# A mixture-of-experts stage: the order of the expert tiles and of their weight loads

## The chip, the cores and the metric

The kernel runs on one core of a Trainium2 chip. The metric is the device time of one execution in microseconds (us); the lower the better. The median of three runs before the change is 1214.71 us.

## The reference, cut to what matters

One step of a backbone layer for 640 tokens (512 latent, 128 context) of width 1024, all in float32. A first half (modulation, projections, short convolution, differential attention, output projection) is not touched by the change. The second half is a routed mixture of experts: each token picks one of four groups and two of its four experts, and gets the weighted sum of their outputs.

```
he = silu(t @ w1[e]) * (t @ w3[e])         # w1[e], w3[e]: 1024 x 512
y  = y + combine[:, e:e+1] * (he @ w2[e])  # w2[e]: 512 x 1024, for the 16 experts
x  = x + gate2 * y
```

## The kernel before, in words

**The stage.** Which expert gets how many tokens is known only on the chip. VectorE sorts the 16 experts by their counts (`expert_order`), and the tile plan is made of ranks: `expert_at(r)` reads the expert of rank r from a register load. Rank 0 is the largest. Couple t (0 to 7) joins expert a of rank 7 - t and expert b of rank 8 + t, so that a large expert stands beside a small one. There are 8 main tiles of 128 token slots and 4 half tiles of 2 x 64 slots. Main tile t < 6 holds 96 tokens of a and 32 of b; main tiles 6 and 7 hold 128 tokens of the two largest experts alone. Half tile j holds 64 tokens of each of the b experts of couples 2j and 2j + 1. Tokens that don't fit run in a loop at the end (`more_chunks`), which is empty here.

**A tile's path.** GpSimd gathers 128 rows of h2 from DRAM (`gather`, three buffers `xg`), TensorE transposes them (`next_tokens`), ScalarE copies the transposes to SBUF (`tokens_T`), TensorE makes gate and up (`main_gate`, `main_up`, and both in one pass for 64 tokens in `half_gate_up`), ScalarE takes silu, VectorE multiplies (`hidden`, `hidden_half`), TensorE transposes the hidden rows (`hidden_T`, `half_hidden_T`), ScalarE copies them, and TensorE multiplies with the down weights (`main_down`, `half_down`) into two psum banks, the same two for every tile (`down_bank` waits for the product of the tile before). VectorE multiplies the result with the gate rows (`rows_made` into `gated`, prepared by `slot_gates`), and GpSimd adds it to `y_scratch` in DRAM by an indirect DMA with addition (`add_rows`). These adds run strictly one after another: each waits for the landing of the one before (`s_put`). A main tile of two experts needs two adds (96 and 32 rows), a half tile two (64 and 64), a tile of one expert one. The last tile isn't added in DRAM: once all adds have landed, its rows are gathered (L913), VectorE adds the tile on SBUF (L1945, L1948), and the sums are put into the outputs.

**Weights.** Each expert has three loads of 2 MB: gate, up, down. All 48 are issued on SyncE's queue in a written order (L654 to L716) into nine buffers: six for gate and up (`gu_unit`, picked by `gate_up_units`), three for down (`down_unit`, by `down_units`). SyncE waits, ahead of each load, for the count that says that its buffer is free, and everything behind waits too. Two of the buffers lie over x and over the DRAM-bound h2 rows of the stage before; so gate and up loads into x wait for `s_outx`, the landing of the stores of x2.

**Order before.** TensorE goes through couples 0 to 7: gate, up, half gate and up, transposes, down, and after every odd couple the half tile's down. In couple 7 the half tile comes first and is woven into the gate of the largest expert's tile. The adds' order is that of `out_main` and `out_half`: 0, 1, half 0, 2, 3, half 1, 4, 5, half 2, 6, half 3, 7. At the stage's start SyncE issues gate a, gate b and up a of couple 0, waits for the first gathered tokens (L687) and for the stores of x2 (L688), and then issues the rest.

Of the kernel before, what the change touches and what calls it, by code (L numbers as in the profile page):

```python
# [12 lines left out]
NT = T // P  # L13
CTX = NT - 1
KT = D // P
# [207 lines left out]
TOKEN_TILES = [col for t in range(COUPLES) for col in ((t,) if t % 2 else (t, COUPLES + t // 2))]  # L223
XG = 3


def out_main(t):

    return t + t // 2 if t + 1 < COUPLES else TILES - 1


def out_half(j):

    return 3 * j + 2 if j + 1 < QUADS else TILES - 2


def gate_up_units():

    unit = {}
    for t in range(COUPLES):  # L240
        unit[("gate", "a", t)] = unit[("gate", "b", t - 2)] if t >= 2 else 4 * t
        unit[("gate", "b", t)] = unit[("up", "b", t - 2)] if t >= 2 else 4 * t + 1
        unit[("up", "a", t)] = unit[("gate", "a", t - 1)] if t else 2
        unit[("up", "b", t)] = unit[("up", "a", t - 1)] if t else 3
    return unit


def down_units():

    unit = {("a", 0): 0, ("b", 0): 1, ("a", 1): 2, ("b", 1): 0}  # L250
    for t in range(2, COUPLES):
        first, second = (("b", "a") if t + 1 == COUPLES else ("a", "b"))
        unit[(first, t)] = unit[("a", t - 1)] if t % 2 == 0 else unit[("b", t - 2)]
        unit[(second, t)] = unit[("b", t - 2)] if t % 2 == 0 else unit[("a", t - 1)]
    return unit
# [3 lines left out]
GU_LOADS = [(part, which, t) for t in range(COUPLES)  # L259
            for part, which in ((("gate", "b"), ("gate", "a"), ("up", "b"), ("up", "a")) if t + 1 == COUPLES  # L260
                                else (("gate", "a"), ("gate", "b"), ("up", "a"), ("up", "b")))]
DOWN_LOADS = [(which, t) for t in range(COUPLES) for which in ("ba" if t + 1 == COUPLES else "ab")]
# [22 lines left out]
def build(nc, io):  # L285
# [4 lines left out]
    with ExitStack() as ctx:  # L290
# [279 lines left out]
        def _(sp):  # L570
# [100 lines left out]
            for t in range(COUPLES - 1):  # L671
                a, b = expert_at(COUPLES - 1 - t), expert_at(COUPLES + t)
                if t == 1:
                    sp.wait_ge(s_late, 1)
                if t >= 2:
                    sp.wait_ge(s_half_mm, t - 1)
                load_gate_up("gate", "a", t, a)
                if t == 0:
                    job_done(sp, "wo", 2 * NT - 1)
                load_gate_up("gate", "b", t, b)  # L680
                if t:
                    sp.wait_ge(s_gate_mm, t)
                load_gate_up("up", "a", t, a)
                if t:
                    sp.wait_ge(s_up_mm, t)
                else:
                    sp.wait_ge(s_xg[0], 16)  # L687
                    sp.wait_ge(s_outx, 16 * NT + 16)  # L688
                load_gate_up("up", "b", t, b)
                if t == 0:  # L690
                    sp.wait_ge(s_x2, 2 * NT)
                    sp.wait_ge(s_last_scaled, 1)
                elif t == 1:
                    sp.wait_ge(s_wtable, NT)
                elif t % 2:
                    sp.wait_ge(s_d, 2 * out_half(t // 2 - 1) + 2)
                elif t:
                    sp.wait_ge(s_d, 2 * out_main(t - 1) + 2)
                load_down("a", t, a)
                if t % 2:  # L700
                    sp.wait_ge(s_d, 2 * out_main(t - 1) + 2)
                elif t:
                    sp.wait_ge(s_d, 2 * out_half(t // 2 - 1) + 2)
                load_down("b", t, b)
            t = COUPLES - 1
            a, b = expert_at(0), expert_at(EXPERTS - 1)
            sp.wait_ge(s_half_mm, t - 1)
            load_gate_up("gate", "b", t, b)
            load_gate_up("gate", "a", t, a)
            sp.wait_ge(s_up_mm, t)  # L710
            load_gate_up("up", "b", t, b)
            load_gate_up("up", "a", t, a)
            sp.wait_ge(s_d, 2 * out_half(t // 2 - 1) + 2)
            load_down("b", t, b)
            sp.wait_ge(s_d, 2 * out_main(t - 1) + 2)
            load_down("a", t, a)  # L716
# [25 lines left out]
        def _(pool):  # L742
# [161 lines left out]
            for t in range(COUPLES - 1):  # L904
                add_main(t)
                gather_next(XG + 2 + out_main(t))
                if t % 2:
                    add_half(t // 2)
                    gather_next(XG + 2 + out_half(t // 2))
            add_half(QUADS - 1)  # L910
# [32 lines left out]
        def _(act):  # L943
# [241 lines left out]
            def hidden_T(n):  # L1185
                act.wait_ge(s_HT, n + 1)
                if n:
                    act.wait_ge(s_d, 2 * out_main(n - 1) + 2)
# [17 lines left out]
            tokens_T(1, half=True)  # L1206
            for t in range(COUPLES - 2):
                silu_main(t)
                silu_half(t)
                hidden_T(t)  # L1210
                tokens_T(2 + out_main(t))
                half_hidden_T(t)
                if t % 2:
                    tokens_T(2 + out_half(t // 2), half=True)
            t = COUPLES - 2
            silu_main(t)
            silu_half(t)
            hidden_T(t)
            tokens_T(TILES - 1)
            half_hidden_T(t)  # L1220
            silu_half(t + 1)
            half_hidden_T(t + 1)
            silu_main(t + 1)
            hidden_T(t + 1)
# [13 lines left out]
        def _(dve):  # L1238
# [642 lines left out]
            def hidden(t):  # L1881
                dve.wait_ge(s_up_mm, t + 1)
                dve.wait_ge(s_sg, t + 1)
                if t:
                    dve.wait_ge(s_HT, t)
# [17 lines left out]
            def slot_gates(n, tile):  # L1903
# [11 lines left out]

            hidden(0)
            hidden_half(0)
            gate_difference()
            slot_gates(0, 0)
            rows_made(0)  # L1920
            slot_gates(1, 1)
            for t in range(1, COUPLES - 1):
                hidden(t)
                hidden_half(t)
                n = out_main(t)
                rows_made(n)
                if t % 2:
                    slot_gates(n + 1, COUPLES + t // 2)
                    rows_made(n + 1)
                    slot_gates(n + 2, t + 1)  # L1930
                elif t < COUPLES - 2:
                    slot_gates(n + 1, t + 1)
            hidden_half(COUPLES - 1)
            slot_gates(TILES - 2, COUPLES + QUADS - 1)
            rows_made(TILES - 2)
            t = COUPLES - 1
            slot_gates(TILES - 1, t)
            hidden(t)
            n = TILES - 1
            dve.wait_ge(s_gate, n + 1)  # L1940
            dve.wait_ge(s_acc, 16)
            for half in range(2):
                dve.wait_ge(s_d, 2 * n + half + 1)
                part = gated[n % 2][:, 512 * half:512 * (half + 1)]
                V.tensor_tensor(part, psum[:, 3072 + 512 * half:3584 + 512 * half], part, mult).then_inc(s_prod, 1)  # L1945
                dve.wait_ge(s_prod, 2 * n + half + 1)
                rows_ = acc[:, 512 * half:512 * (half + 1)]
                last = V.tensor_tensor(rows_, rows_, part, add)  # L1948
# [24 lines left out]
        def _(pe):  # L1973
# [467 lines left out]
            def main_gate(t):  # L2441
                pe.wait_ge(s_xgT, TOKEN_TILES.index(t) + 1)
                if t:
                    pe.wait_ge(s_sg, t)
# [200 lines left out]
```

## Time and profile before

| | |
|---|---|
| median of 3 runs | 1214.71 us (1213.96 to 2465.71) |
| profiled execution, own time | 1214.03 us |
| its span in the profile | 1212.2 us |
| TensorE busy | 1162.1 us, 96% of the span |
| VectorE, ScalarE, GpSimd busy | 44%, 19%, 27% |
| DMA moved | 206.48 MB, mean 170 GB/s |
| chain that ended last | PE 90%, DMA 6%, DVE 2%, issue 1% |
| DMA, in 40 slices of 30.3 us | 9844320022200222222112214641169999999974 |

The digits of the last line are the mean busy share of the 16 DMA engines in tenths (9 is 90% or more). The expert stage takes up the last quarter of the span, from about 887 us. All times in the rows are us from the start of the span.

### The profile page before, as it was taken

The numbers are of one execution on the slowest core, as the hardware profiler recorded it, in microseconds if no ns is written. First come the engines' busy times: TensorE is split into PE (matmuls) and PEld (weight loads), VectorE is DVE, ScalarE is ACT, GpSimd is POOL, SyncE is SP. The second block draws the span as 40 slices with busy tenths as digits, with TensorE's granted clock in tenths as the row PEclk, the third lists the DMA queues.
The fourth block names the chain that finished last, engine by engine and source line by source line (L and its number), as shares of the span: only waits on it lengthen the run. The fifth ranks groups of instructions, "written<-read, shape, count | busy, mean of one in ns | idle before, by whom it ended". The sixth has DMA issues, their size and how long they took to land.

```text
span 1212.2 us, 14456 instructions
## 1 busy us (share of the span) xinstructions
PE 1162.1 (96%) x5750; PEld 711.3 (59%) x5751; DVE 537.4 (44%) x1047; ACT 226.0 (19%) x478; POOL 321.2 (27%) x269
## 2 busy tenths in 40 slices
PE   4999999999999999999999999999988999999994
PEld 1467677677777777777777777755543333333432
DVE  2463369365596675265334433535582211111121
ACT  3212247322473001100110011002111111111000
POOL 0464700277103233233433333100001021121111
PEclk9999999999999999999999999999978999999998
DMA  9844320022200222222112214641169999999974
GB/s 351 310 153 165 126 79 1 18 71 78 79 1 1 70 70 71 70 70 70 70 70 69 70 70 168 227 143 69 70 261 395 411 410 405 396 404 410 403 304 135
DMA packets 52611, 206.48 MB, mean 170 GB/s; under 512 B 3433, under 2 KB 4009, under 8 KB 46352
## 3 DMA queue, kind: packets, MB, share of 16 engines
q1 hardware_dynamic: 47120, 187.82, 40.1%
q0 software_dynamic: 4672, 15.63, 4.7%
q10 hardware_dynamic: 752, 2.11, 0.4%
q8 instruction: 46, 0.75, 0.3%
q14 instruction: 21, 0.17, 0.0%
HBM read 192.51 MB, written 16.29 MB: 172 GB/s over the span
## 4 chain that ended last, share of the span: by engine, by line
PE 90%; DMA 6%; DVE 2%; issue 1%; ACT 0%; POOL 0%; SPq 0%; POOLq 0%; DVEq 0%
PE psum L2260 35%; PE psum L2066 12%; PE psum L2436 6%; PE psum L2324 6%; PE psum L2460 4%; PE psum L2168 4%; PE psum L2044 4%; PE psum L1986 3%; PE psum L2228 3%; PE psum L2498 3%; PE psum L2512 2%; DMA weight_ring<-in_w 2%; PE psum L2438 2%; PE psum L2202 1%; DMA weight_ring<-in_w_ada 1%; PE psum L2402 1%
## 5 line engine op out<-in xcount | busy, mean ns | idle before, releaser
L2260 PE MATMUL psum<-arena,weight_ring 128*128 128x320 f32 x928 | 256.9, 432 | 0.0
L2260 PEld LDWEIGHTS psum<-arena,weight_ring 128*128 128x128 f32 x928 | 175.9, 190 | 72.7
L765 POOL TENSOR_TENSOR weight_ring<-weight_ring 128x512 f32<-128x512 f32 x80 | 105.0, 1313 | 353.8 <-DMA weight_ring<-in_w_in 202.9
L2260 PE MATMUL psum<-x,weight_ring 128*128 128x320 f32 x640 | 179.5, 432 | 0.0
L2260 PEld LDWEIGHTS psum<-x,weight_ring 128*128 128x128 f32 x640 | 121.1, 190 | 49.6
L766 POOL TENSOR_TENSOR weight_ring<-weight_ring 128x512 f32<-128x512 f32 x80 | 111.2, 1390 | 0.0
L1540 DVE TENSOR_TENSOR arena<-psum,arena 128x320 f32<-128x320 f32 x124 | 59.4, 487 | 91.9 <-PE psum L2260 91.2
L2066 PE MATMUL psum<-weight_ring,x 128*128 128x256 f32 x384 | 88.0, 380 | 0.0
L2436 PE MATMUL psum<-weight_ring,arena 128*32 128x512 f32 x512 | 78.7, 609 | 1.1 <-ACT arena L1170 1.1
L2066 PEld LDWEIGHTS psum<-weight_ring,x 128*128 128x128 f32 x384 | 71.7, 190 | 10.7 <-issue 1.1
L2324 PE MATMUL psum<-weight_ring,arena 128*128 128x512 f32 x160 | 71.8, 596 | 0.0
L2066 PE MATMUL psum<-weight_ring,arena 128*128 128x256 f32 x288 | 67.6, 381 | 0.0
L1540 DVE TENSOR_TENSOR arena<-psum,ropeC 128x320 f32<-128x320 f32 x40 | 19.6, 491 | 102.6 <-PE psum L2260 102.5
L1134 ACT ACTIVATE ropeC<-psum 128x320 f32<-128x320 f32 x28 | 12.2, 437 | 263.7 <-PE psum L2260 231.6
L2066 PEld LDWEIGHTS psum<-weight_ring,arena 128*128 128x128 f32 x288 | 53.3, 190 | 10.8 <-issue 4.3
L1090 ACT ACTIVATE arena<-psum,softmax_stats 128x640 f32<-128x640 f32 x64 | 50.5, 792 | 7.4 <-DVE softmax_stats L1465 7.4
L1465 DVE TENSOR_REDUCE softmax_stats<-psum 128x2 f32<-128x1280 f32 x32 | 47.7, 1490 | 6.7 <-PE psum L2168 6.5
L948 ACT ACTIVATE arena<-psum 128x512 f32<-128x512 f32 (+1 forms) x49 | 26.9, 552 | 123.7 <-PE psum L2081 59.7
L872 POOL DMA_INDIRECT y_scratch<-arena,slot_rows_out x11 | 19.1, 1738 | 111.6 <-DVE arena L1914 68.7
L2324 PEld LDWEIGHTS psum<-weight_ring,arena 128*128 128x128 f32 x160 | 29.3, 190 | 31.2 <-issue 31.1
L2044 PE MATMUL psum<-weight_ring,arena 128*64 128x512 f32 x192 | 44.2, 613 | 2.7 <-ACT arena L959 2.7
L2168 PE MATMUL psum<-arena 64*128 64x128 f32 (+3 forms) x256 | 46.3, 467 | 0.0
(348 smaller groups left out, 1471.4 us busy)
## 6 DMA issues: line engine op xcount, KB each, us to landing
arena<-in_w SPq DMA_DIRECT2D x22, 2048.0 KB, 18.4
weight_ring<-in_w SPq DMA_DIRECT2D x21, 2048.0 KB, 25.4
weight_ring<-in_w_in SPq DMA_DIRECT2D x16, 2048.0 KB, 8.4
arena<-in_w_ada SPq DMA_DIRECT2D x6, 2048.0 KB, 11.5
x<-in_w SPq DMA_DIRECT2D x5, 2048.0 KB, 25.5
weight_ring<-in_w_ada SPq DMA_DIRECT2D x8, 1024.0 KB, 14.3
x<-in_x_sample SPq DMA_DIRECT2D x2, 2048.0 KB, 12.2
weight_ring<-in_w_conv_out SPq DMA_DIRECT2D x2, 2048.0 KB, 7.8
```

The source lines that it names most:

```text
L765: nc.gpsimd.tensor_tensor(out[:, 0:2], a_[:, 0:2], b_[:, 0:2], op)
L766: nc.gpsimd.tensor_tensor(out[:, 2:4], a_[:, 2:4], b_[:, 2:4], op).then_inc(signal, 1)
L1090: last = A(prob[n % 2][:, c, :], S[:, KEYS * c:KEYS * (c + 1)], ACT.Exp, bias=st[:, c:c + 1], accum_out=st[:, 4 + c:5 + c])
L1465: V.reduce_max(sm[:, 8 * (n % 4):8 * (n % 4) + 2], S2, axis=AX, negate=True).then_inc(s_max, 1)
L1540: return V.tensor_tensor(out, product_psum(q, name), value, add)
L2044: last = mm(ps[LANE * half:LANE * (half + 1), 0:512], hT[:, k, HALF * half:HALF * half + LANE], w, start=(k == 0), stop=(k == KT - 1))
L2066: last = mm(ps[:, 0:256], x_[:, k, :], w_[:, k, :], start=(k == 0), stop=(k == 3))
L2168: last = mm(psum[:, base + KEYS * c + lo:base + KEYS * c + hi], q, kT[64 * c:64 * (c + 1), h, key:key + hi - lo], start=True, stop=True)
L2260: last = mm(product_psum(q, name), w[:, k, :], src[:, k, :], start=(k == 0), stop=(k == 3))
L2324: last = mm(ps[:, 0:512], mixT[:, k, P * i:P * (i + 1)], w[:, k, :], start=(k == 0), stop=(k == KT - 1))
L2436: last = mm(out[rows_, :], xgT[:, k, rows_], (b if lane == 3 else a)[:, k, :], start=(k == 0), stop=(k == KT - 1))
L2460: mm(half_psum[gate:gate + LANE, :], tokens, gate_w[:, k, :], start=(k == 0), stop=(k == KT - 1))
```

## The change: what it does

The tile of the second largest expert (main tile 6, `FIRST`), which has no b half, runs ahead of couple 0. Its loads are the first three, down included. At the end the half tile's part of the smallest but one expert (b of couple 6) runs before the down of couple 5, half tile 2's down ahead of it, and then the smallest expert and the largest (`LAST`). So the order of the outputs is 6, 0, 1, half 0, 2, 3, half 1, 4, half 2, 5, half 3, 7. The wait of SyncE for the first gathered tokens is gone; waits for `s_outx`, for the late modulation (`s_late`), for the h2 stores (`s_h2out`) and for the weight table stand where the new buffers need them. Two small steps of TensorE (the late rows' transpose and the row table's shift) move ahead of the first tokens, and VectorE multiplies both halves of the last tile before it waits for the gathered rows.

```
+FIRST, LAST = COUPLES - 2, COUPLES - 1
+MAINS = [FIRST] + list(range(WHOLE)) + [LAST]
+TOKEN_TILES = [FIRST, 0, COUPLES, 1, 2, COUPLES + 1, 3, 4, COUPLES + 2, 5, LAST, COUPLES + 3]
+OUT_TILES = [FIRST, 0, 1, COUPLES, 2, 3, COUPLES + 1, 4, COUPLES + 2, 5, COUPLES + 3, LAST]
...
+GU_LOADS = ([("gate", "a", FIRST), ("up", "a", FIRST)]
+            + [(part, which, t) for t in range(WHOLE) for part in ("gate", "up") for which in "ab"]
+            + [(part, which, t) for which, t in (("b", FIRST), ("b", LAST), ("a", LAST)) for part in ("gate", "up")])
+DOWN_LOADS = [("a", FIRST)] + [(which, t) for t in range(WHOLE) for which in "ab"] + [("b", FIRST), ("b", LAST), ("a", LAST)]
...
@@ SyncE
+            first = expert_at(LAST - FIRST)
+            load_gate_up("gate", "a", FIRST, first)
+            job_done(sp, "wo", 2 * NT - 1)
+            load_gate_up("up", "a", FIRST, first)
+            sp.wait_ge(s_x2, 2 * NT)
+            sp.wait_ge(s_last_scaled, 1)
+            load_down("a", FIRST, first)
+            for t in range(WHOLE):
+                a, b = expert_at(LAST - t), expert_at(COUPLES + t)
                 if t == 1:
-                    sp.wait_ge(s_late, 1)
-                if t >= 2:
+                    sp.wait_ge(s_gate_mm, before(FIRST) + 1)
+                elif t:
                     sp.wait_ge(s_half_mm, t - 1)
                 load_gate_up("gate", "a", t, a)
                 if t == 0:
-                    job_done(sp, "wo", 2 * NT - 1)
+                    sp.wait_ge(s_outx, 16 * NT + 16)
+                elif t == 1:
+                    sp.wait_ge(s_up_mm, before(FIRST) + 1)
                 load_gate_up("gate", "b", t, b)
-                if t:
-                    sp.wait_ge(s_gate_mm, t)
+                if t == 0:
+                    sp.wait_ge(s_late, 1)
+                else:
+                    sp.wait_ge(s_gate_mm, before(t - 1) + 1)
                 load_gate_up("up", "a", t, a)
                 if t:
-                    sp.wait_ge(s_up_mm, t)
-                else:
-                    sp.wait_ge(s_xg[0], 16)
-                    sp.wait_ge(s_outx, 16 * NT + 16)
+                    sp.wait_ge(s_up_mm, before(t - 1) + 1)
                 load_gate_up("up", "b", t, b)
...
+                load_down("a", t, a)
+                if t == 0:
                     sp.wait_ge(s_wtable, NT)
...
+            t = WHOLE - 1
+            sp.wait_ge(s_half_mm, t)
+            load_gate_up("gate", "b", FIRST, small)
+            load_gate_up("up", "b", FIRST, small)
+            sp.wait_ge(s_gate_mm, before(t) + 1)
+            load_gate_up("gate", "b", LAST, b)
+            sp.wait_ge(s_up_mm, before(t) + 1)
+            load_gate_up("up", "b", LAST, b)
+            sp.wait_ge(s_half_mm, t + 1)
+            load_gate_up("gate", "a", LAST, a)
+            load_gate_up("up", "a", LAST, a)
+            sp.wait_ge(s_d, 2 * out_half(t // 2) + 2)
+            load_down("b", FIRST, small)
+            sp.wait_ge(s_d, 2 * out_main(t) + 2)
+            load_down("b", LAST, b)
+            load_down("a", LAST, a)
...
@@ TensorE
+            weight_table(range(2))
+            next_tokens(0)
+            main_gate(FIRST)
+            weight_table(range(2, NT))
+            main_up(FIRST)
             next_tokens(1)
+            hidden_T(FIRST)
+            main_gate(0)
             pe.wait_ge(s_late_copied, 1)
             pe.wait_ge(s_shifted, 1)
+            main_down(FIRST)
+            next_tokens(2)
+            for t in range(WHOLE):
+                if t:
+                    main_gate(t)
                 main_up(t)
                 half_gate_up(t)
                 hidden_T(t)
+                next_tokens(3 + t + t // 2)
                 half_hidden_T(t)
+                if t + 1 < WHOLE:
+                    main_down(t)
+                    if t % 2:
+                        next_tokens(5 + 3 * (t // 2))
+                        half_down(t // 2)
+            t = WHOLE - 1
+            next_tokens(5 + 3 * (t // 2))
+            half_gate_up(FIRST)
+            half_down(t // 2)
+            half_hidden_T(FIRST)
+            main_down(t)
+            half_gate_up(LAST)
...
+            main_part(LAST, "gate", gate_psum, range(0, 2))
+            half_hidden_T(LAST)
+            main_part(LAST, "gate", gate_psum, range(2, 3))
             half_down(QUADS - 1)
+            main_part(LAST, "gate", gate_psum, range(3, KT)).then_inc(s_gate_mm, 1)
+            main_up(LAST)
+            hidden_T(LAST)
+            main_down(LAST)
...
@@ VectorE
+            hidden(FIRST)
             hidden(0)
             hidden_half(0)
             gate_difference()
+            slot_gates(0)
             rows_made(0)
```

## Rows read from the trace of the kernel before

**Rows 1.** Chain of waits, expert stage: start us, us, what.
```profile
1072.00 25.82 DMA weight_ring<-in_w
...
1105.02 0.57 PE psum L2460
1112.04 0.68 PE psum L2470 x4
...
1114.24 7.00 PE psum L2498 x64
1121.24 1.09 PE psum L2402 x8
...
1129.35 13.93 PE psum L2438 x32
```

**Rows 2.** Issues at 1004.28, 1072.43, 1159.59: engine, operation, count, KB, us to landing.
```profile
arena<-in_w SPq DMA_DIRECT2D x1, 2048.0 KB, 28.1
...
arena<-in_w SPq DMA_DIRECT2D x1, 2048.0 KB, 32.2
...
arena<-in_w SPq DMA_DIRECT2D x1, 2048.0 KB, 17.9
```

**Rows 3.** Waits, 900 us to the end: total us, times, longest us.
```profile
PE psum L2436 <- DMA weight_ring<-in_w: 2.9, 1, 2.9
```

**Rows 4.** Chain of waits, start of the expert stage.
```profile
895.69 11.29 DMA h_scratch<-arena
...
907.82 4.32 DMA arena<-h_scratch,slot_tokens
...
914.19 1.03 ACT arena L1170
915.27 8.98 PE psum L2436 x64
```

**Rows 5.** SyncE's own waits, 850 us to the end.
```profile
SPq L688 <- DMA y_scratch<-x: 20.3, 1, 20.3
...
SPq L659 <- DMA arena<-h_scratch,slot_tokens: 2.8, 1, 2.8
```

**Rows 6.** Stretch: us; PE, PEld, DVE, ACT, POOL busy; PEclk; DMA share; GB/s.
```profile
908.00:912.00 4.00, 2.41 (x8) 1.92 (x7) 2.49 (x10) 0.00 (x0) 2.78 (x3) 0.50 0.62 182
```

**Rows 7.** Gathers: the seven from 960 to 1140; the one issued at 936.24.
```profile
DMA to landing us min/median/max: 11.9/13.6/14.2
...
arena<-h_scratch,slot_tokens POOLq DMA_INDIRECT x1, 27.4
```

**Rows 8.** VectorE in order of time, couple 0.
```profile
943.35 0.74 DVE L1894 SCALAR_TENSOR_TENSOR slot_one_hots<-psum,ropeC,ropeS 64x512 f32<-64x512 f32 x1 [6.81 <-ACT ropeS L1183]
950.49 1.23 DVE L1877 TENSOR_TENSOR arena<-arena 128x1024 f32<-128x1024 f32 x1 [6.40 <-DMA arena<-rows_scratch]
...
953.07 1.29 DVE L1914 TENSOR_TENSOR arena<-psum,arena 128x512 f32<-128x512 f32 x2
```

**Rows 9.** GpSimd in order of time, the adds of tiles 5, half 2, 6, half 3.
```profile
1122.78 1.74 POOL L872 DMA_INDIRECT y_scratch<-arena,slot_rows_out x1 [14.55 <-DVE arena L1914]
1134.93 1.32 POOL L872 DMA_INDIRECT y_scratch<-arena,slot_rows_b x1 [10.41 <-DMA y_scratch<-arena,slot_rows_out]
1142.90 1.77 POOL L872 DMA_INDIRECT y_scratch<-arena,slot_rows_out x1 [6.65 <-DMA y_scratch<-arena,slot_rows_b]
1154.07 1.41 POOL L872 DMA_INDIRECT y_scratch<-arena,slot_rows_q x1 [9.40 <-DMA y_scratch<-arena,slot_rows_out]
1164.24 1.57 POOL L872 DMA_INDIRECT y_scratch<-arena,slot_rows_out x1 [8.76 <-DMA y_scratch<-arena,slot_rows_q]
1180.40 1.73 POOL L872 DMA_INDIRECT y_scratch<-arena,slot_rows_out x1 [14.59 <-DVE arena L1914]
1186.28 1.42 POOL L872 DMA_INDIRECT y_scratch<-arena,slot_rows_q x1 [4.15 <-DMA y_scratch<-arena,slot_rows_out]
```

**Rows 10.** Chain of waits, the end.
```profile
1191.12 11.10 DMA x<-y_scratch,slot_rows_out
```

More of the change, by code:

```diff
@@ L232, in out_half @@
 def out_half(j):
-    return 3 * j + 2 if j + 1 < QUADS else TILES - 2
+    return OUT_TILES.index(COUPLES + j)
 def gate_up_units():
[L239 to L244, printed above, removed]
+    unit = {("gate", "a", FIRST): 0, ("up", "a", FIRST): 1, ("gate", "a", 0): 2, ("gate", "b", 0): 3, ("up", "a", 0): 4, ("up", "b", 0): 5}
@@ L245, in gate_up_units @@
+    unit[("gate", "a", LAST)], unit[("up", "a", LAST)] = unit[("gate", "b", t)], unit[("up", "b", t)]
     return unit
 def down_units():
[L250 to L254, printed above, removed]
+    unit = {("a", FIRST): 0, ("a", 0): 1, ("b", 0): 2, ("a", 1): 0, ("b", 1): 1}
@@ L255, in down_units @@
+    for t in range(2, WHOLE):
+        unit[("a", t)] = unit[("a", t - 1)] if t % 2 == 0 else unit[("b", t - 2)]
+        unit[("b", t)] = unit[("b", t - 2)] if t % 2 == 0 else unit[("a", t - 1)]
+    t = WHOLE - 1
+    unit[("b", FIRST)], unit[("b", LAST)], unit[("a", LAST)] = unit[("b", t - 1)], unit[("b", t)], unit[("a", t)]
     return unit
 GU_UNIT, DOWN_UNIT = gate_up_units(), down_units()
[L259 to L261 removed]
@@ L704, in _ @@
                 load_down("b", t, b)
[L705 to L715, printed above, removed]
@@ L902, in add_half @@
                 add_rows(out_half(j), LANE, P, idx_q[0:LANE, j:j + 1])
[L904 to L910, printed above, removed]
+            for n, tile in enumerate(OUT_TILES[:-1]):
+                if tile < COUPLES:
+                    add_main(tile)
+                else:
+                    add_half(tile - COUPLES)
+                gather_next(XG + 2 + n)
             t = COUPLES - 1
@@ L1918, in _ @@
             gate_difference()
-            slot_gates(0, 0)
+            slot_gates(0)
             rows_made(0)
[L1921 to L1940, printed above, removed]
+            slot_gates(1)
+            for t in range(WHOLE):
+                if t:
+                    hidden(t)
+                    hidden_half(t)
+                if t + 1 < WHOLE:
+                    rows_made(out_main(t))
+                    slot_gates(out_main(t) + 1)
+                    if t % 2:
+                        rows_made(out_half(t // 2))
+                        slot_gates(out_half(t // 2) + 1)
+            hidden_half(FIRST)
+            rows_made(out_half(WHOLE // 2 - 1))
+            slot_gates(out_main(WHOLE - 1))
+            rows_made(out_main(WHOLE - 1))
+            hidden_half(LAST)
+            slot_gates(out_half(QUADS - 1))
+            rows_made(out_half(QUADS - 1))
+            slot_gates(TILES - 1)
+            hidden(LAST)
+            rows_made(TILES - 1)
             dve.wait_ge(s_acc, 16)
             for half in range(2):
[L1943 to L1946, printed above, removed]
+                dve.wait_ge(s_prod, 2 * TILES - 1 + half)
                 rows_ = acc[:, 512 * half:512 * (half + 1)]
-                last = V.tensor_tensor(rows_, rows_, part, add)
+                last = V.tensor_tensor(rows_, rows_, gated[(TILES - 1) % 2][:, 512 * half:512 * (half + 1)], add)
             last.then_inc(s_y, 1)
```

137 lines of the change are left out of this document (58 added, 79 removed).

## The prediction

> **What bounds it now.** I read the page's slices first, then the chain of waits, the landing of single loads, SyncE's own waits, 4 us stretches at the start of the expert stage, and VectorE and GpSimd in order of time. The slices' DMA line has two full parts: one at the very start and the last quarter, from about 910 us to 1170 us. In that quarter the 48 expert loads of 2 MB pass through nine buffers. The chain of waits over it is TensorE almost without a break: a couple is gate and up (13.9 us), the half tile (7.0), three groups of transposes (2.2 together, the first 0.68) and down (7.0), and every second couple a token tile's transposes and a half tile's down (1.1 and 7.0) [rows 1]. So TensorE has about 34 us per couple of six loads. The 23rd load (down a of couple 3) lands at 1004.28 + 28.1 = 1032.4, the 48th at 1159.59 + 17.9 = 1177.5 [rows 2]: 25 loads in 145.1 us, 5.8 each, about 35 us per couple. The two are nearly equal. In the whole stage TensorE waits for weights once, 2.9 us [rows 3]. Whatever delays TensorE's first gate, or lengthens what follows its last adds, goes to the end; whatever only brings weights sooner is worth at most that 2.9 us.
>
> **The start.** The first gate begins at 915.27. Before it stand the store of the last tile's h2 (issued 895.69, landed 11.29 later), then the first gather (4.32), two more steps and the copy (1.03) [rows 4]. SyncE has issued three loads by 888.8 and then stands still, 20.3 us for the x2 stores and a further 2.8 for the first gather [rows 5]. Between 908 and 912 the DMA engines are only 0.62 busy [rows 6]: that is the gap in which the gather runs. The change removes the 2.8 us and puts a fourth load before the wait, but the wait for the x2 stores stays. New order on SyncE: gate and up of the second largest expert at 887, its down after the scaled h2 (about 891.5), gate of couple 0 at 892, then the x2 stores (909 to 910), then at once gate b, up a, up b and, since the h2 stores have landed too, down a. That is 8 MB offered just when the first gather is on its way, with a rest of the fourth load ahead of it. SyncE then stands before down b of couple 0, which waits for the weight table, for TensorE's first gate.
>
> What the h2 store costs: it ran among three loads for all of its 11.29 us; it runs among four, so the same 11.3, with an upper bound of 4.7 more if all the extra 2 MB is served before it (2 MB at the 5.8 us spacing, less the 1.1 us for which the stores run on after the third load). I take 0.3. The first gather: nothing slower than 4.32 if the loads don't touch it, up to 14.2 if it is as the seven later gathers, which run under a full weight stream and take 11.9, 13.6 and 14.2 (least, median, most) [rows 7]. Each of those follows an add on its own queue, so I take 12.0, near the least: +7.7. Together the first gate comes at 923.3, **+8.0 us**; bounds 0 and +14.6. The engine was cold at 915 as well: the first gate took 8.98 us against 7.0 for a later one [rows 1, 4], so that cost is in both.
>
> What a page would make of it: the Trainium skill, "DMA: Bandwidth & Descriptors", section "Queues, rings and completion order", says that each DMA engine takes the queues that have work in turn, a packet at a time. With fair turns the gather would hardly suffer; no gather of the later stage bears that out, and it is a rival below.
>
> **The large tile first.** The tile needs three loads and no half tile. TensorE's work for it (gate and up 13.93, down 7.0, hidden transposes 0.68, one token tile 1.1: **22.8 us**) is only moved from the end to the front. Three things change with the move. First, main_gate(0) stands right behind its token transposes with only a hidden transpose (0.68) to cover the 1.03 us copy: +0.45. Against it, the small transposes of the row table (0.5) now run before the first tokens arrive: -0.5. Second, TensorE's down of couple 0 now needs the psum bank that VectorE empties, and VectorE reads it only after hidden_half(0). From the end of the half tile: the silu, then hidden_half ends 1.4 us on [rows 8], then gate difference, slot gates and the first product, 950.49 to 953.76, another 3.3 us [rows 8]. TensorE is there after 2.2 us of transposes, so it waits 4.7 + 0.1 - 2.2 = **+2.6**; before, the first down used a fresh bank. Lower bound 0, if the three VectorE steps had run earlier, which their order excludes. Third, the weight table, the long integer chain and the gate rows on GpSimd's queue keep their distance from the first gate, and the gathers of the fourth and fifth tile, which share their queue with the gate rows and took up to 27.4 us [rows 7], are wanted some 30 us after their issue: nothing, with little to spare.
>
> **Weights in the middle.** I laid out the new order of loads, each 5.8 us behind its predecessor's landing or its own issue, whichever is later, and the issue by TensorE's steps of [rows 1]. Up b of couple 5, the load that was 2.9 us late (issued 1072.00, landed 25.82 later), now lands at 1123 and is used at 1129, since TensorE starts later and the stream earlier: **-2.9** [rows 1, 3]. The SyncE queue has gaps of its own: while it waits for down(0) the DMA runs dry for some 7 us. That costs nothing, because TensorE is behind.
>
> **The tail.** Call H the end of half_down(2), 1129.35 before [rows 1]. Ahead of it now stands the moved tile, a half tile (7.0) in place of a down (7.0), and one more copy that nothing covers, since the half tile follows its own token transposes: +1.1. So H = 1129.35 + 8.0 + 22.8 - 0.5 + 0.45 + 2.6 - 2.9 + 1.1 = 1160.9. Behind H TensorE has 0.6 + 7.0 (down 5) + 7.0 (half) + 6.95 (gate) + 0.6 + 7.0 (half_down(3)) + 6.95 (up) + 2.3 + 7.1 = 45.5 us and ends at 1206.4.
>
> The adds to y on GpSimd's queue run strictly one after another. Before, behind half_down(2) came two adds for it and a single one for tile 6 (all 128 rows, ready early), and GpSimd then stood idle until the last half tile. Now two adds follow H, two for main tile 5 (96 and 32 rows), two for the last half tile. Under weights the steps are 12.15 and 7.97 for a main tile, 11.17 and 10.17 for a half tile; without weights 5.88 and 4.84 for a half tile [rows 9]. The first starts 1.4 after H (the product and as much again to the issue). The last two loads are issued after down 5, H + 7.6, and by the same layout the stream ends about H + 25. So: 1.4 + 11.2 + 10.2 = H + 22.8 for the loaded pair; for tile 5 I take 7.5 (between 5.88 and 12.15, nearer the unloaded one as the stream ends in it) + 4.8; then 5.9 + 4.8 for the last pair, whose rows are ready at H + 26.4, long before. The last gather goes at H + 45.9 and takes 11.1 [rows 10], as the copies of y run beside it again: 1217.9, against 1191.12 + 11.10 and a product's start, 1202.3. TensorE's 1206.4 is then 11.5 ahead, so it is the adds that end the kernel. VectorE multiplies both halves before it waits for the gather: two of its four operations leave the end, 0.65 to 0.7 each [rows 8]: **-1.4**. Bounds of the adds: all six without weights, the last pair starting at H + 26.4, give 8.8 less; tile 5 fully under weights gives 7.8 more.
>
> **Sum.** 1202.3 to 1217.9 is +15.6, less 1.4: +14.2. In parts: start 8.0, first tile 2.55, stall -2.9, uncovered copy 1.1, adds beyond TensorE about 6.9, fewer operations -1.4. On the profiled span of 1212.2 that is 1226.4; the execution's own time lies 1.8 above its span (1214.03), and the median of the runs, 1214.71, another 0.7. Forecast **1229**.
>
> **Rivals.**
> - *Gather untouched and adds in an idle stream.* If the first gather keeps its 4.32 us and the weight stream, which starts a load ahead, is over when the tail's adds start, 8.0 and 8.8 fall away: 1229 - 16.8 = about 1212, no gain but none lost. For it: SyncE loses 2.8 us of standing still, and the DMA is a load ahead at 909. Against it: [rows 7], and that the last weights are asked for only at H + 7.6. 0.18, spread 1208 to 1217.
> - *Fair turns.* If the gather's queue gets equal bytes with the weights, half a megabyte takes 2.5 instead of 1.25 us at 420 GB/s: 5.6 us, a start of +1.6 and a time of 1223. The rule of the Trainium skill named above would do this. 0.14, spread 1218 to 1224.
> - *The last weights late.* The half tiles' weights are wanted soon after they can be asked for. Gate b and up b of the moved expert go out right after down(4) and are used 25.6 us later; down b of the last expert goes out at H + 7.6 and is used at H + 18. Single loads took 25.8 [rows 1], 28.1 and 32.2 us [rows 2]. It decides from a time to landing over 25.6 us in the first place and over 10.4 in the second. At 32.2 and 25.8 us TensorE waits 6.6 and 15.4 us; in the second place the last half tile then ends at H + 40.4, and with 1.4 + 10.7 + 11.1 behind it the gather lands at H + 63.6 in place of H + 57. The end goes 6.6 + 6.6 further: 1242, slower by over 2%. For it: the DMA is at its full rate all along. Against it: with a start 8 us later, TensorE asks later for each load, and the stream has idle gaps. 0.13, spread 1239 to 1250.
>
> **Chances.** My forecast 0.55, own range 1222 to 1238. Two per cent, about what a measurement of this kernel can tell from no change, is 1190.4 and 1239.0. Faster needs more than every gain together: 0.02. Slower: the third rival and the upper edge of the forecast, 0.15. The rest 0.83. The range 1211 to 1241 leaves out a part of the first rival's low end and most of what lies in the third's upper half.
>
> **What would show it.** The first gather lands after 917, gate at 920 to 926, not 915: start right. A gap of 2 to 3 us ahead of the first down of couple 0 released by VectorE's product. No wait of TensorE for up b in couple 5. GpSimd without idle time between the adds from half_down(2) to the last gather, which is issued some 10 us after the last half tile's rows are ready. Wrong would be a gate at 916, GpSimd idle before the last pair of adds, or TensorE waiting for weights near the end.

## The result, and the profile after

The changed kernel takes 1225.54 us (median of 4 runs) against 1214.47 for the kernel before on the same chip: a ratio of 1.0095, with a 95% interval of 1.0075 to 1.0115. It is slower by about 11 us, beyond the interval and within 2%. One execution of the kernel before took 2465.71 us and has no part in the ratio. The forecast was 1229, that is 14 us slower.

The profiled execution has a span of 1223.3 us against 1212.2. The page's slices (TensorE, its granted clock, the DMA engines; tenths, 40 slices of 30.6 us) look as before but for the last ones, where TensorE is less busy, and for one DMA slice at an 8, between 949 and 979 us:

```profile
PE   4999999999999999999999999999979999999893
...
PEclk9999999999999999999999999999969999999997
DMA  9844320022200222222112225441199899999974
```

The chain of waits of the changed kernel (start us, us, what) at the start of the expert stage, to be read against [rows 4]:

```profile
896.26 10.79 DMA h_scratch<-arena
...
907.89 7.28 DMA arena<-h_scratch,slot_tokens
915.21 1.99 PE psum L2428 x8
917.21 1.03 ACT arena L1195
918.29 9.67 PE psum L2464 x16
```

The h2 store is no slower (10.79 for 11.29), the first gather takes 7.28 us in place of 4.32, and the first gate begins at 918.29: 3.0 us later, and cold (at the lower clock) for longer (9.67 for 8.98). SyncE stands before its fifth load for the x2 stores, 19.3 us, and issues it at 914.06 (start, us, line, operation):

```profile
914.06 0.33 SPq L671 DMA_DIRECT2D x<-in_w  x1
```

In the middle the chain shows VectorE ahead of the down of couple 0, and toward the end a load (L2526 is main_down, L2488 half_gate_up, L2540 half_down):

```profile
968.59 0.60 ACT ropeS L1208
969.21 0.74 DVE slot_one_hots L1920
969.96 1.14 DVE arena L1902
971.12 1.30 DVE arena L1933
972.44 0.70 DVE arena L1941
973.28 7.07 PE psum L2526 x64
...
1109.64 7.05 PE psum L2526 x64
1119.72 24.96 DMA x<-in_w
1144.82 0.62 PE psum L2488
1145.50 0.79 PE psum L2488
1146.35 0.79 PE psum L2488
...
1153.60 6.90 PE psum L2540 x31
```

The 8 is the forecast gap of the weight queue: SyncE may issue the next load only when down(0) is done, at 980.4. The first row is a 4 us stretch in it, the others show the stream before and after it (us; busy time of PE, PEld, DVE, ACT, POOL; granted clock; DMA share; GB/s). TensorE waits for no load until 1141 us.

```profile
972.00:976.00 4.00, 2.72 (x28) 1.11 (x32) 2.89 (x4) 0.00 (x0) 1.33 (x1) 1.00 0.22 90
960.00:980.00 20.00, 17.45 (x128) 7.02 (x124) 7.08 (x8) 2.49 (x4) 2.74 (x2) 1.00 0.73 255
1000.00:1050.00 50.00, 50.00 (x382) 18.21 (x382) 8.88 (x11) 6.59 (x10) 8.27 (x6) 1.00 1.00 379
1100.00:1150.00 50.00, 45.94 (x317) 17.48 (x315) 6.87 (x8) 6.60 (x10) 7.34 (x5) 0.97 1.02 407
```

The load in the chain is up b of the moved expert, for the half tile that now runs ahead of the down of couple 5. TensorE's waits between 1100 and 1150 us (total, times, longest) and the stretches around it, with the same columns, show what it cost: 3.6 us idle, and after them a clock of 0.66 in the mean, so that part of the half tile ran at the lower of the two levels (0.79 us a step, for 0.42).

```profile
PE psum L2488 <- DMA x<-in_w: 3.6, 1, 3.6
```

```profile
1140.00:1145.00 5.00, 1.34 (x10) 1.18 (x12) 0.00 (x0) 1.33 (x3) 0.00 (x0) 1.00 1.02 403
1145.00:1150.00 5.00, 5.00 (x17) 1.73 (x16) 0.00 (x0) 0.00 (x0) 0.00 (x0) 0.66 1.01 433
```

The Trainium skill, "TensorE: Matmul & The Clock Gate", Part 1 on the clock gate, says that the throttled level is the default and that activity lifts it. The stretches agree: 1.00 before the wait, 0.66 after it, 1.00 again from 1150 us.

And GpSimd in order of time at the end (start, us, line, operation, idle before it and what ended it), for [rows 9]:

```profile
1161.98 1.72 POOL L898 DMA_INDIRECT y_scratch<-arena,slot_rows_out  x1 [23.24 <-DVE arena L1941]
1171.94 1.41 POOL L898 DMA_INDIRECT y_scratch<-arena,slot_rows_q  x1 [8.24 <-DMA y_scratch<-arena,slot_rows_out]
1182.05 1.77 POOL L898 DMA_INDIRECT y_scratch<-arena,slot_rows_out  x1 [8.71 <-DMA y_scratch<-arena,slot_rows_q]
1188.78 1.32 POOL L898 DMA_INDIRECT y_scratch<-arena,slot_rows_b  x1 [4.96 <-DMA y_scratch<-arena,slot_rows_out]
1193.13 1.78 POOL L898 DMA_INDIRECT y_scratch<-arena,slot_rows_out  x1 [3.03 <-DMA y_scratch<-arena,slot_rows_b]
1198.94 1.41 POOL L898 DMA_INDIRECT y_scratch<-arena,slot_rows_q  x1 [4.03 <-DMA y_scratch<-arena,slot_rows_out]
1203.69 1.00 POOL L938 DMA_INDIRECT x<-y_scratch,slot_rows_out  x1 [3.34 <-DMA y_scratch<-arena,slot_rows_q]
```

The first of these adds waits for the product of half tile 2 (23.24 us of idle time). From 1161.98 on GpSimd waits for nothing but its own adds: each is released by the landing of the one before. Tile 5's pair of adds (1182.05, 1188.78) stands between that of half tile 2 and that of half tile 3. The last gather is issued at 1203.69 and lands 11.18 us later; the span ends 8.4 us on, where it was 10.0.

### The profile page after: what moved, and what is told of

It is laid out like the page before. It is cut to its first block, busy times and chain, and to the rows that moved or that the text cites. A ratio compares the mean times of both kernels' runs of the same rounds, so it can differ in the third digit from the quotient of the medians.

```text
span 1223.3 us, 14457 instructions
## 1 busy us (share of the span) xinstructions
PE 1164.7 (95%) x5750; PEld 714.6 (58%) x5751; DVE 536.5 (44%) x1047; ACT 226.1 (18%) x478; POOL 322.0 (26%) x269
## 4 chain that ended last, share of the span: by engine, by line
PE 87%; DMA 9%; DVE 2%; issue 1%; ACT 0%; SPq 0%; POOL 0%; POOLq 0%; DVEq 0%
PE psum L2286 35%; PE psum L2092 12%; PE psum L2462 6%; PE psum L2350 5%; PE psum L2070 4%; PE psum L2194 4%; PE psum L2488 3%; PE psum L2012 3%; PE psum L2254 3%; PE psum L2526 3%; DMA x<-in_w 2%; PE psum L2540 2%; DMA y_scratch<-arena,slot_rows_out 2%; PE psum L2464 1%; PE psum L2228 1%; DMA y_scratch<-arena,slot_rows_q 1%
```

## The experiments

All are edits of the changed kernel, unless said otherwise. The kernel before took between 1214.5 and 1216.9 us in the different sessions, so ratios to it are compared, not times. e1 to e4 ran together on one chip, so e1, which turned out as the changed kernel, is also the measure for the other three: by their medians e2 is 3.6 us under it, e3 4.0, e4 4.8. H is again the end of half_down(2).

**e1, the token wait put back.**

```
                 if t == 0:
+                    sp.wait_ge(s_xg[0], 16)
                     sp.wait_ge(s_outx, 16 * NT + 16)
```

> The changed kernel with the wait of the weight queue for the first gathered tokens put back (ahead of gate b of couple 0, beside the wait for the x2 stores). Theory A: in the changed kernel the loads behind the wait were held by the x2 stores until 914.06 anyway, and the first gather landed at 915.2; what slowed it from 4.32 to 7.28 us is the fourth load, issued before. Then the wait costs the queue some 1.2 us and gives TensorE nothing: first gate at 918.3 +- 0.5, time within 1 us of the changed kernel (about 1225.5). Theory B, loads issued at 914 delay the gather's end: gate at 916 to 917, 1.5 to 2 us faster at the start, time about 1223.5.

Ratio 1.0099 (1.0078 to 1.0120): as the changed kernel. First gate at 918.69, the loads behind the wait at 915.72 instead of 914.06. Theory A. Taking out the wait for the first gathered tokens is worth nothing measurable here: the x2 stores, whose landing also has to be waited for, hold the queue nearly as long.

**e6, that part alone on the kernel before** (L687 taken out).

```
-                    sp.wait_ge(s_xg[0], 16)
                     sp.wait_ge(s_outx, 16 * NT + 16)
```

> The kernel before, with only the wait of the weight queue for the first gathered tokens taken out: this part of the change alone. The x2 stores land at 909, the first gather at 912.1, so three loads are offered at 909.3 while the gather is under way. Theory A (a gather among weights takes 11 to 13 us, as those later in the stage): the first gate moves from 915.3 to 918 to 922, and the time rises by 1 to 5 us. Theory B (equal turns): the gather lands at most 1.3 us later, and the weights are 2.8 us earlier, which takes up to 2.9 us off the one wait in the middle: time 1 to 2 us lower.

Ratio 0.9995 (0.9981 to 1.0009). By the trace neither theory: the first gather took 3.98 us and the first gate came at 915.53. The next load was issued at 910.55, 2.3 us after the gather; I take that as too late to meet most of its rows, which no run tests. The waits in the middle did not shrink either (4.1 us in two pieces, for 2.9). By the time no change is seen, but the interval, 2.3 us less to 1.1 us more, holds theory B's 1 to 2 us as well.

**e8, the fourth load behind the x2 stores, and e7, two more loads ahead of them.** In e8:

```
-                load_gate_up("gate", "a", t, a)
                 if t == 0:
                     sp.wait_ge(s_outx, 16 * NT + 16)
-                elif t == 1:
+                load_gate_up("gate", "a", t, a)
+                if t == 1:
```

> The changed kernel with the fourth load (gate a of couple 0) held behind the x2 stores too, so that three loads run ahead of the first gather as in the kernel before. Theory A: that fourth load is what lengthens both the x2 stores (landed 913.8 instead of 909) and the first gather (7.3 instead of 4.3). The stores land at 909 to 910, the first gather at 912 to 914 (the loads offered at 910 still meet its end), the first gate at 915.5 to 917: 1 to 3 us earlier at the start. At the end it shows only as far as the weights keep up: the wait at half_gate_up(FIRST) grows from 3.6 us, so the time falls by 0 to 2 us. Theory B: the gather is slowed by the stores and not by the load; the gate stays at 918.

In e7:

```
                 load_gate_up("gate", "a", t, a)
                 if t == 0:
+                    sp.wait_ge(s_late, 1)
+                    load_gate_up("up", "a", t, a)
+                    load_gate_up("up", "b", t, b)
                     sp.wait_ge(s_outx, 16 * NT + 16)
...
```

> The changed kernel with up a and up b of couple 0 issued ahead of the wait for the x2 stores, as soon as the late modulation has freed their buffers (about 903 in place of 914.5), so that the first gather runs under a full stream of weights all the way. Theory A (full weight stream, 11.9 to 14.2 us a gather): the first gather, 4.3 us before and 7.3 in the changed kernel, takes 11 to 14 us and the first gate comes at 922 to 925. Theory B (equal turns between queues): 7 to 8 us as in the changed kernel, where the stream was already full to 912, and the gate stays at 918 to 919.

The chain of waits of e8, and then that of e7:

```profile
907.90 4.46 DMA arena<-h_scratch,slot_tokens
...
915.50 9.15 PE psum L2464 x16
```

```profile
906.47 12.15 DMA arena<-h_scratch,slot_tokens
...
921.75 10.00 PE psum L2464 x16
```

With three loads ahead the gather takes 4.46 us, with four 7.28, with six 12.15. The fourth load also moves the x2 stores' landing, and with it the next loads, from 910.4 (e8) to 914.06. e7's one timed run was 1230.2. So a gather inside a full stream costs 12 us, the price that the prediction took; what it had wrong is which stream the gather would meet. Equal bytes for both queues, the rival, would have given 5.6 us: half a megabyte in 12.15 us is some 43 GB/s, a tenth of the 431 that the engines moved meanwhile. The weights got 3.7 of those 5.2 MB, the x2 stores' queue 0.9, the gathers' queue 0.6. e8's ratio is 1.0081 (1.0065 to 1.0098), 0.0014 under that of the changed kernel, too near to be told apart by the intervals. Its trace shows where most of the 2.8 us went: 1.7 into a cold down of couple 0 (8.77 us for 7.07), and the wait at the moved expert's half tile grew to 3.8.

**e3, VectorE's gates before the first hidden.**

```
             hidden(FIRST)
-            hidden(0)
-            hidden_half(0)
             gate_difference()
             slot_gates(0)
             rows_made(0)
             slot_gates(1)
+            hidden(0)
+            hidden_half(0)
```

> The changed kernel with VectorE's gate difference, slot gates and products of the first tile ahead of hidden(0) and hidden_half(0). Theory A: TensorE's wait of 2.5 us before main_down(0) is made by that order alone; it goes, and all behind it comes 2.5 us earlier: time about 1223. Theory B: weights are what holds the middle (half_gate_up(FIRST) already waited 3.57 us for them), so an earlier TensorE only waits longer there: the 2.5 us come back as a wait of 5 to 6 us, and the time stays within 1 us of 1225.5.

Ratio 1.0068 (1.0048 to 1.0088), 0.0027 under the changed kernel's. The 2.5 us wait is gone. It was worth more in executions where the clock had fallen in it: in the traces of e1, e4, e5 and e8 the down of couple 0 took 8.77 us, in those of the changed kernel, e2 and e7 7.07, with the same 2.5 us ahead of it. So the edit is theory A's in the main. Whether a part went to the weights, as theory B has it, is not shown: the wait at the half tile is 4.3 us here and 3.6 in the changed kernel, but 4.3 in e1 too, where the gates stand as they were.

**e2, the moved expert's loads ahead of down b of couple 5.**

```
+                elif t + 1 == WHOLE:
+                    break
...
                 load_down("b", t, b)
+            last_b = b
...
             load_gate_up("gate", "b", FIRST, small)
             load_gate_up("up", "b", FIRST, small)
+            sp.wait_ge(s_d, 2 * out_main(t - 1) + 2)
+            load_down("b", t, last_b)
```

> The changed kernel with gate b and up b of the moved expert issued ahead of down b of couple 5 and its wait for main_down(4), as soon as half_gate_up(4) has freed their buffers (9 us earlier). Theory A: TensorE's wait of 3.57 us at half_gate_up(FIRST) comes from the late issue (1119.72, three register loads after down b); it goes, and with it the four cold steps behind it (1.7 us): half_down(2) ends 4 us earlier and the time falls by about 4 us, to 1221.5. Theory B: the DMA stream is full, so the lateness only moves to the next load in the order (down b of couple 5 at main_down(5), or down b of the last expert at half_down(3)), and the time stays within 1 us of 1225.5.

Ratio 1.0061 (1.0043 to 1.0078). By the ratio theory A (0.0034 under the changed kernel's). The trace is less kind: the loads go out at 1108.74 instead of 1119.29 and the wait is gone, but TensorE waits 1.2 us in couple 5 and 3.1 us at half_down(3), where it did not before, and half_down(2) ends only 1.5 us earlier, counted from the first gather's issue, or 2.5 counted from the first gate. So the wait moved in part, as theory B has it. One trace doesn't settle how much of the ratio's 4 us is this edit.

**e5, two adds fewer.** This version leaves out the adds of tile 5, so its output lacks those rows; it was run once, to see the order of events.

```
             for n, tile in enumerate(OUT_TILES[:-1]):
-                if tile < COUPLES:
+                if tile == WHOLE - 1:
+                    pass
+                elif tile < COUPLES:
                     add_main(tile)
...
```

> The changed kernel with the two adds of main tile 5 to y left out (its rows are missing from the output; all else is done). Theory A: behind half_down(2) the end is made by the six strictly ordered adds, not by TensorE. With four, the first pair ends 21.5 us after H (the end of half_down(2)), GpSimd waits for the last half tile's rows at about H + 27, and the last gather goes at H + 37.5 instead of H + 43.2: the end is 5 to 6.5 us nearer to H, and TensorE (H + 46) then ends 2 to 3 us before the gather lands instead of 8. Theory B: TensorE or the weights set the end; then the distance from H to the span's end (62.8 us) stays within 1 us.

GpSimd in order of time:

```profile
1162.12 1.72 POOL L898 DMA_INDIRECT y_scratch<-arena,slot_rows_out  x1 [27.11 <-DVE arena L1944]
1171.57 1.41 POOL L898 DMA_INDIRECT y_scratch<-arena,slot_rows_q  x1 [7.74 <-DMA y_scratch<-arena,slot_rows_out]
1187.35 1.72 POOL L898 DMA_INDIRECT y_scratch<-arena,slot_rows_out  x1 [14.37 <-DVE arena L1944]
1193.13 1.41 POOL L898 DMA_INDIRECT y_scratch<-arena,slot_rows_q  x1 [4.06 <-DMA y_scratch<-arena,slot_rows_out]
1197.96 1.00 POOL L940 DMA_INDIRECT x<-y_scratch,slot_rows_out  x1 [3.42 <-DMA y_scratch<-arena,slot_rows_q]
```

H is at 1160.6 here. The last gather goes out at H + 37.4 instead of H + 43.2, and the span ends at H + 57.1 instead of H + 62.8. The 14.37 us of idle time are back: GpSimd again waits for the last half tile. Theory A: in the changed kernel with the adds of tile 5 the end comes 5.7 us later behind H.

**e4, the old order of the tail around tile 5.**

```
-OUT_TILES = [FIRST, 0, 1, COUPLES, 2, 3, COUPLES + 1, 4, COUPLES + 2, 5, COUPLES + 3, LAST]
+OUT_TILES = [FIRST, 0, 1, COUPLES, 2, 3, COUPLES + 1, 4, 5, COUPLES + 2, COUPLES + 3, LAST]
...
             load_down("b", FIRST, small)
-            sp.wait_ge(s_d, 2 * out_main(t) + 2)
             load_down("b", LAST, b)
...
+            main_down(t)
             half_gate_up(FIRST)
             half_down(t // 2)
             half_hidden_T(FIRST)
-            main_down(t)
             half_gate_up(LAST)
```

> The changed kernel with main_down(5) back ahead of the moved expert's half tile and half_down(2), the adds, gates and last down loads in that order too (down b of both small experts after half_down(2)). Theory A: the end is made by the strictly ordered adds, which in the changed kernel start with half tile 2 after an idle 23 us. Now tile 5's two adds start 15 us earlier in that gap, and the half tile's weights have 7 us more to arrive, so the 3.57 us wait and its cold steps go too. By steps of 12.2 and 8 for tile 5, 10 and 7 for half tile 2, 5.8 and 4.7 for half tile 3, the last gather lands near 1209 instead of 1214.9: time about 1219.5. Theory B: TensorE's steps set the end, or down b of the last expert, now asked for 12 us before its use, comes late by 5 us or more: time 1224 or above.

Ratio 1.0050 (1.0034 to 1.0067), 0.0045 or 5.5 us under the changed kernel's: near the size of theory A, but not by its path. Both of its gains were there (no wait at the half tile, tile 5's adds early), and theory B took a part back. The chain of waits:

```profile
1156.48 6.90 PE psum L2539 x31
1163.83 15.20 DMA arena<-in_w
1179.27 9.86 PE psum L2539 x32
1190.60 5.08 DMA y_scratch<-arena,slot_rows_out
```

half_down(3) waits 4.1 us for down b, asked for only after half_down(2) together with its sister, and then runs cold: 9.86 us for 7.0.

**e9, e10, e11, toward a version that is faster.** e9 is e3 and e4 together, with another buffer for one of the two loads:

```
-    unit[("b", FIRST)], unit[("b", LAST)], unit[("a", LAST)] = unit[("b", t - 1)], unit[("b", t)], unit[("a", t)]
+    unit[("b", FIRST)], unit[("b", LAST)], unit[("a", LAST)] = unit[("b", t - 1)], unit[("a", t)], unit[("b", t)]
...
+            sp.wait_ge(s_d, 2 * out_main(t) + 2)
+            load_down("b", LAST, b)
             sp.wait_ge(s_d, 2 * out_half(t // 2) + 2)
             load_down("b", FIRST, small)
...
```

> The changed kernel with the tail order of e4, the early gates of e3, and the down weights of the smallest expert put into the buffer of tile 5's a half, so that they are asked for behind main_down(5) and only one load (down b of the moved expert) is asked for behind half_down(2). Theory A: in e4 half_down(3) waited 4.1 us for two loads asked for together (15.2 us to land) and then ran cold (9.9 us for 7.0). With one load of some 8 us and 12 us of work ahead of it, that wait and the cold steps go (7 us), the early gates take 2.5 to 4.3 us more, and the last gather then waits for the adds again: it lands near 1203 to 1206, the span is 1211 to 1214, ratio to the kernel before 0.998 to 1.002. Theory B: the stream of weights is the floor, and each wait removed comes back at the next load: the ratio stays at 1.004 to 1.005, as e4.

e10 adds the edit of e8:

> e9 and in addition the fourth load held behind the x2 stores (e8), so that the first gate comes at 915.5. Theory A: with the slack that the new tail leaves to the last weights, the 2.8 us of the start, of which e8 kept 1.7, reach the end: ratio 0.0015 to 0.0025 under that of e9, and below 1, faster than the kernel before by 0.1 to 0.4%. Theory B: the later start of the stream costs the weights what TensorE gains: ratio as e9 within 0.0008.

Ratios: e9 1.0016 (1.0003 to 1.0029), e10 0.9998 (0.9985 to 1.0011). e9's ratio is in the range of theory A, but the wait that theory A took away is still there: 5 us before half_down(3), in both. e10 is 0.0018 under e9, as theory A has it; the two intervals overlap, but the traces say the same: from the first gather's issue to the end 306.9 us for 309.9. So the 2.8 us of the start, of which e8 showed little, now reach the end. But it is level with the kernel before, not below it. In e10 half_down(3) also runs cold (TensorE in order of time, idle time before it in brackets; then the stretch's clock):

```profile
1170.48 9.96 PE L2540 MATMUL psum<-arena 128*64 128x512 f32 x32 [4.94 <-issue]
```

```profile
1170.00:1180.00 10.00, 9.52 (x32) 3.13 (x32) 0.69 (x1) 0.00 (x0) 1.40 (x1) 0.68 0.48 140
```

"Issue" names no releaser; the DMA engines are full until then (1.00 at 399 GB/s in the ten us before), and down b of the last pair was asked for 16 us earlier, so I read it as that load, whose landing the profile does not give. e11 fills the gap with matmuls that are ready:

```
-            main_part(LAST, "gate", gate_psum, range(2, 3))
+            main_part(LAST, "gate", gate_psum, range(2, KT)).then_inc(s_gate_mm, 1)
             half_down(QUADS - 1)
-            main_part(LAST, "gate", gate_psum, range(3, KT)).then_inc(s_gate_mm, 1)
```

> e10 with the whole gate of the largest expert's tile ahead of half_down(3), in place of its first three steps, so that 4.3 us of matmuls stand where e10 idles 5 us for the last down weights and then runs cold. Theory A (the weight stream is the floor at this point): half_down(3) still starts when its weights have landed, about 1170 to 1171, the idle time falls to 1 us or less, the clock stays up and half_down(3) takes 7.0 us in place of 9.96: the last pair of adds starts 2 to 3 us earlier, ratio 0.9975 to 0.9985, faster than the kernel before. Theory B: the adds of half tile 2 (landed at about 1181 in e10) are the bound and not half_down(3): the last pair cannot start before 1181.9 and the ratio stays at 0.9998 within 0.0008.

Its TensorE in order of time:

```profile
1166.49 5.42 PE L2464 MATMUL psum<-weight_ring,arena 128*128 128x512 f32 x12
1173.19 7.09 PE L2540 MATMUL psum<-arena 128*64 128x512 f32 x32 [1.28 <-issue]
```

Ratio 0.9985 (0.9974 to 0.9996): faster than the kernel before, barely but beyond its interval, and 1.1% faster than the changed kernel. The idle time is 1.28 us and half_down(3) warm again, and the last pair of adds starts 2.3 us earlier than in e10, counted from the first gather's issue: theory A. From the first gather's issue to the end it needs 305.1 us in its profiled execution, e10 306.9, the changed kernel 315.4, the kernel before 304.4: one trace each doesn't show the last 0.15%, which rests on the timed runs alone, and e11 is the best of several versions tried. Its interval overlaps that of e10.

## Why the prediction was right, and where it was not

The total and the sign were right, 1229 for 1225.5, and H almost exactly, 1160.9 for 1160.5. The sign has its reason in the start and in the six adds of the tail, and both were foreseen. That H came out so near is luck: two of its terms were off by 4 to 5 us, in opposite directions, and made up for each other. Behind H the adds cost 2.7 us less than forecast.

- **The start, +8.0 forecast, +3.0 measured: the step that failed.** The price of a gather in a full stream was right (12.0; e7 shows 12.15). The step "then the x2 stores (909 to 910), then at once gate b, up a, up b" failed: the fourth load held the x2 stores back too, to 914.06, so that SyncE offered the 8 MB only when the gather was all but landed. I had let the x2 stores land as with three loads, and had the 8 MB slow the gather. In the runs the fourth load delayed the stores by 3.7 us and the gather by 2.8 (e8). The 8 MB did not slow it: held back until it had landed (e1), they left the first gate where it was.
- **The first gate cold in both: nearly.** 9.67 for 8.98, 0.7 not foreseen.
- **The first tile moved.** Its work is where it was put. The wait for VectorE before down of couple 0 was forecast at 2.6 and is 2.5. That the clock can fall in it, another 1.7 us, was not foreseen (the 8.77 us above).
- **The wait in couple 5, -2.9: gone as forecast.** Through all six couples TensorE waits for no weights. But the same sum held that no other wait would come. One did, 3.57 us and its cold steps, 4.2 in all beyond the uncovered copy. It is the first place of the third rival, and its threshold of 25.6 us was right: the half tile could have started some 25.7 us after main_down(4) ended, and the load landed 28.0 us after it. SyncE had issued it 3.0 us after that end, as it reads three expert numbers from memory behind down b (1116.71; gate b goes out at 1119.29), which was not in my layout. But this time alone does not explain the wait. The DMA engines were full all the while (1.02 from 1100 to 1150), and the load ahead, down b, landed only at 1134.1, 15 us after gate b was issued; and where the two loads went out 10.5 us earlier (e2), waits came at two other places. What the layout had too small is the time per load: from the end of the gap at 980.4 to this landing 27 loads took 6.1 us each, not 5.8, with 379 GB/s from 1000 to 1050 where the kernel before moved 402. At 5.8 the load would have come at 1137, in time. That the gap costs nothing, as the layout had it, rests on that spacing too. Why the stream was slower there, and whether a shorter gap alone would have saved the wait, no run shows. The rival's second place, down b of the last expert, stayed out of the changed kernel and came in e4, at 4.1 us.
- **The tail.** Six adds in a row set the end, as forecast. e5 confirms it from the other side. The last gather goes at H + 43.2, forecast H + 45.9: its steps are 9.96 and 10.11 for 11.2 and 10.2, then 6.73, 4.35, 5.81 and 4.75 for 7.5, 4.8, 5.9 and 4.8.
- **Two operations off the end, -1.4:** 8.4 for 10.0 us from the last gather's landing to the end.

Measured, the span's +11.1 are: start 3.0, cold gate 0.7, order of the first tile 2.3, wait in couple 5 -2.9, copy and new wait 1.1 + 4.2, adds beyond TensorE about 4.2 (forecast 6.9), the end -1.5. Where did the intended gain go? The wait removed held nothing that its removal shows (e1, e6), and the order that hides the small experts' work puts one add more, and 23 us of idle time before it, on the only chain that could not be shortened.

## What to carry to other kernels

A wait on a queue is worth removing only if the next wait behind it is met earlier: here the next one fell at nearly the same time, and a prefetch ahead of it pushed it back further. When tiles are reordered, write down for each of the strictly ordered small steps (here adds to DRAM, 4 to 12 us each) when its input is ready in the new order, as idle time in the middle of such a chain comes back in full at the end. Where two resources are equally full, a wait taken away can show up in part at the next one (e2, e4), so look in the trace for where it went. And add up small gains: e3, e4 and e8 alone are 0.0027, 0.0045 and 0.0014 under the changed kernel, 0.0086 together, and e10, which joins them with another buffer for one load, is 0.0097 under it.

## What the runs showed of the hardware that was not expected

- A 512 KB indirect gather took 4.0 to 4.6 us where three loads ran ahead of it (the kernel before, e6, e8, e10, e11), 7.3 to 8.6 where the fourth lasts into it, and 12.15 under a full stream (e7). The gathers' queue then got about a tenth of the bytes.
- After an idle time of 2.5 us on TensorE, with 2.2 us of transposes ahead of it, the granted clock was lower in four of seven traces of the same code (a mean of 0.57 to 0.62 over the 4 us behind it in e1, e4, e5 and e8, 1.00 in the changed kernel, e2 and e7), which cost 1.7 us more. The same wait has two prices.
- SyncE took about 2.2 us to read three expert numbers between two loads (1116.71, with its issue of 0.33, to 1119.29).
